# x and the column vectors transposed on the host; the first two convolution tiles taken from x before its division by the root

## What was changed

The host now hands over x with the meta tokens ahead of it already transposed (`x_t`, two halves of four channel blocks), and all column vectors as one array of columns (`cols_in`). VectorE multiplies the transposed x by `norm1_g` (`xg`), and the first two convolution tiles (`RAW`) multiply `xg`. ScalarE squares the transposed x, VectorE adds the eight blocks, one TensorE product with a matrix of ones sums over partitions and gives every partition the sums of all tokens, and ScalarE and VectorE make the row of reciprocal roots from it (`rstd_row`). `hnT` is `xg` times this row, on VectorE; the two tiles that used `xg` are multiplied by the row before their convolution. The transposes at the start are gone. The first weight block is loaded in two halves of 1 MB, the first of them ahead of the table of constants. x with tokens on partitions, used for the residual, is loaded later, ahead of block Z0. The small projection follows the third tile instead of the first.

```diff
--- before.py
+++ after.py
...
 PAIRS = HEADS // 2
 NB = {name: n for n, name in enumerate(BLOCKS)}
 RING = 5
-NORM_ORDER = (0, RT, 1)
-K_ORDER = (1, 0) + tuple(range(2, KD))
+RAW = 2
...
@@ -151,16 +148,18 @@
 
 
     early = ssmT.rearrange("p k t -> p (k t)")
-    xn = split(early[:, 0:3 * D], 3)
-    rows1 = early[:, 3 * D:3 * D + P]
-    rows2 = early[:, 3 * D + P:3 * D + 2 * P]
+    xT = split(early[:, 0:KD * T_ALL], KD)
+    early_rest = early[:, KD * T_ALL:]
+    xg = split(last_slot[:, 0:KD * T_ALL], KD)
+    start_rest = last_slot[:, KD * T_ALL:]
+    squares = [early_rest[:, 0:4 * T_ALL], start_rest[:, 0:4 * T_ALL]]
+    rstd_row, unscaled = start_rest[:, 4 * T_ALL:5 * T_ALL], split(start_rest[:, 5 * T_ALL:7 * T_ALL], RAW)
...
+    def conv_weights(j, k):
+        if j < 4:
+            return weights[:, SLOT:2 * SLOT].rearrange("p (h k c) -> p h k c", h=2, k=KD)[:, j // 2, k, P * (j % 2):P * (j % 2) + P]
+        return wslot(f"X{j // 4}")[:, k, P * (j % 4):P * (j % 4) + P]
+
...
@@ -338,17 +343,9 @@
     with block:
         @block.sync
         def _(sp):
-            for t in NORM_ORDER:
-                if t < RT:
-                    sp.dma_start(hrow[:, t, :], x[0, P * t:P * t + P, :]).then_inc(x_in[t], 16)
-                else:
-                    sp.dma_start(hmeta[0:N_META, :], meta_tokens).then_inc(x_in[t], 16)
-            sp.dma_start(rows1[96:120, :], conv_b[0].rearrange("(j p) -> j p", p=P)).then_inc(rows_in, 16)
-            sp.dma_start(rows1[120:128, :], norm1_g[0].rearrange("(j p) -> j p", p=P)).then_inc(rows_in, 16)
-            sp.dma_start(rows2[0:16, :], ssm_norm_g[0].rearrange("(j p) -> j p", p=P)).then_inc(rows_in, 16)
-            sp.dma_start(rows2[16:24, :], norm2_g[0].rearrange("(j p) -> j p", p=P)).then_inc(rows_in, 16)
-            for i, v in enumerate((dt_bias, a_log, d_skip)):
-                sp.dma_start(bc[:, i, :], v[0].partition_broadcast(P)).then_inc(vec_in, 16)
+            sp.dma_start(xT[:, 0:4, :], x_t[0].rearrange("p (k t) -> p k t", k=4)).then_inc(x_in[0], 16)
+            sp.dma_start(cols[:, :], cols_in).then_inc(rows_in, 16)
+            sp.dma_start(xT[:, 4:8, :], x_t[1].rearrange("p (k t) -> p k t", k=4)).then_inc(x_in[1], 16)
...
             lower, upper = slice(0, SLOT), slice(SLOT, 2 * SLOT)
             for n, name in enumerate(BLOCKS):
-                if name == "X0":
-                    sp.wait_ge(rows_in, 80)
...
+                if name == "Z0":
+                    sp.dma_start(hrow, x[0].rearrange("(t p) d -> p t d", p=P)).then_inc(hrow_in, 16)
                 if name == "S":
+                    sp.dma_start(weights[:, SLOT:SLOT + SLOT // 2], w_blocks[0, :, 0:SLOT // 2]).then_inc(x0_in, 16)
+                    sp.dma_start(const[:, :], const_dram[:, :]).then_inc(const_in, 16)
                     sp.dma_start(weights[:, 0:S_COLS], w_small).then_inc(slot_in[0], 16)
+                    sp.dma_start(bc.rearrange("p i h -> p (i h)"), heads_in).then_inc(vec_in, 16)
+                elif name == "X0":
+                    sp.dma_start(weights[:, SLOT + SLOT // 2:2 * SLOT], w_blocks[0, :, SLOT // 2:]).then_inc(slot_in[1], 16)
                 else:
                     at = n % RING * SLOT
                     sp.dma_start(weights[:, at:at + SLOT], w_blocks[n - 1]).then_inc(slot_in[n % RING], 16)
...
                 return pe.transpose(dst, src, ident[0:src.shape[0], 0:src.shape[0]])
 
-            pe.wait_ge(const_in, 16)
-            pe.wait_ge(rows_in, 80)
-            turn(bank(0)[:, 0:P], rows1)
-            turn(bank(0)[:, P:P + 24], rows2[0:24, :]).then_inc(cols_ps, 1)
-            pe.wait_ge(cols_ok, 1)
-            for i, t in enumerate(NORM_ORDER):
-                pe.wait_ge(xn_ok, i + 1)
-                for k in K_ORDER:
-                    mm = turn(bank(k)[:, real(t) if t < RT else slice(0, N_META)], xn[0:P if t < RT else N_META, t, P * k:P * k + P])
-                    if i == len(NORM_ORDER) - 1:
-                        mm.then_inc(xnT_ps, 1)
-
...
 
             for j in range(CONV_TILES):
-                name = f"X{j // 4}"
-                if j % 4 == 0:
-                    loaded(pe, name)
+                if j == 0:
+                    pe.wait_ge(x0_in, 16)
+                elif j == 2 or j % 4 == 0:
+                    loaded(pe, f"X{j // 4}")
                 if j >= 7:
                     pe.wait_ge(conv_ok, j - 6)
-                for i, k in enumerate(K_ORDER):
+                for k in range(KD):
                     if j == 0:
-                        pe.wait_ge(hnT_ok, i + 1)
-                    mm = pe.matmul(bank(1 + j % 7)[:, 0:T_ALL], wslot(name)[:, k, P * (j % 4):P * (j % 4) + P], hnT[:, k, :],
-                                   start=(i == 0), stop=(i == KD - 1))
+                        pe.wait_ge(xg_ok, k + 1)
+                    elif j == RAW:
+                        pe.wait_ge(hnT_ok, k + 1)
+                    mm = pe.matmul(bank(1 + j % 7)[:, 0:T_ALL], conv_weights(j, k), (xg if j < RAW else hnT)[:, k, :],
+                                   start=(k == 0), stop=(k == KD - 1))
                 mm.then_inc(conv_ps, 1)
                 if j == 0:
+                    pe.wait_ge(sums_ok, 4)
+                    pe.matmul(bank(0)[:, 0:T_ALL], ones, squares[0][:, 0:T_ALL], start=True, stop=True).then_inc(sums_ps, 1)
+                if j == RAW:
                     small_proj()
                 if j == 9:
 
+                    pe.wait_ge(const_in, 16)
                     pe.wait_ge(dt_dve, 3)
                     pe.wait_ge(small_ok, 1)
                     for t in range(3):
...
-            act_e.dma_start(const[:, :], const_dram[:, :]).then_inc(const_in, 16)
-            act_e.dma_start(rows1[0:96, :], conv_w[0].rearrange("w (j p) -> (w j) p", p=P)).then_inc(rows_in, 16)
-            act_e.wait_ge(zeroed, 2)
+            act_e.wait_ge(zeroed, 3)
             act_f(stat[:, 9:10], stat[:, 8:9], ACT.Sqrt)
-            for i, t in enumerate(NORM_ORDER):
-                n = P if t < RT else N_META
-                src = hrow[:, t, :] if t < RT else hmeta[0:n, :]
-                act_e.wait_ge(x_in[t], 16)
-                act_f(xn[0:n, t, :], src, ACT.Square, accum_out=stat[0:n, t:t + 1]).then_inc(sq1, 1)
-                act_e.wait_ge(sq1, i + 1)
-                act_f(stat[0:n, 3 + t:4 + t], stat[0:n, t:t + 1], ACT.Sqrt, scale=1.0 / D, bias=stat[0:n, 8:9]).then_inc(rstd1, 1)
+            for i in range(2):
+                act_e.wait_ge(x_in[i], 16)
+                act_f(squares[i], xT[:, 4 * i:4 * i + 4, :].rearrange("p k t -> p (k t)"), ACT.Square).then_inc(sq1, 1)
+            act_e.wait_ge(sums_ps, 1)
+            act_f(rstd_row, bank(0)[:, 0:T_ALL], ACT.Sqrt, scale=1.0 / D, bias=stat[:, 8:9]).then_inc(root1, 1)
             act_e.wait_ge(small_ps, 1)
             copy(small[:, 0:2, :].rearrange("p t c -> p (t c)"), bank(0)[:, 0:208])
             copy(small[0:N_META, 2, :], bank(0)[0:N_META, 208:312]).then_inc(small_ok, 1)
...
 
-            for i, t in enumerate(NORM_ORDER):
-                n = P if t < RT else N_META
-                src = hrow[:, t, :] if t < RT else hmeta[0:n, :]
-                dve.wait_ge(rstd1, i + 1)
-                link(V.reciprocal(stat[0:n, 3 + t:4 + t], stat[0:n, 3 + t:4 + t]))
-                V.tensor_scalar(xn[0:n, t, :], src, stat[0:n, 3 + t:4 + t], None, ALU.mult).then_inc(xn_ok, 1)
-            dve.wait_ge(cols_ps, 1)
-            V.tensor_copy(cols1[:, :], bank(0)[:, 0:P])
-            V.tensor_copy(cols2[:, :], bank(0)[:, P:P + 24]).then_inc(cols_ok, 1)
-            dve.wait_ge(cols_ok, 1)
-            for i, k in enumerate(K_ORDER):
-                dve.wait_ge(xnT_ps, i + 1)
-                V.tensor_scalar(hnT[:, k, :], bank(k)[:, 0:T_ALL], g1_col[k], None, ALU.mult).then_inc(hnT_ok, 1)
-
-            dve.wait_ge(small_ok, 1)
-            dve.wait_ge(vec_in, 48)
-            link(V.tensor_tensor(dt_x, small[:, :, 72:104], bc[:, 0, :].unsqueeze(1).broadcast_to([P, 3, 32]), ALU.add))
-            V.scalar_tensor_tensor(out=dt_n, in0=dt_x, scalar=-1.0, in1=dt_x, op0=ALU.mult, op1=ALU.min).then_inc(dt_dve, 1)
+            V.memset(ones, 1.0).then_inc(zeroed, 1)
+            dve.wait_ge(rows_in, 16)
+            for i in range(2):
+                dve.wait_ge(x_in[i], 16)
+                for k in range(4 * i, 4 * i + 4):
+                    V.tensor_scalar(xg[:, k, :], xT[:, k, :], g1_col[k], None, ALU.mult).then_inc(xg_ok, 1)
+            dve.wait_ge(sq1, 2)
+            for n in (4, 2, 1):
+                other = squares[1][:, 0:4 * T_ALL] if n == 4 else squares[0][:, n * T_ALL:2 * n * T_ALL]
+                V.tensor_tensor(squares[0][:, 0:n * T_ALL], squares[0][:, 0:n * T_ALL], other, ALU.add).then_inc(sums_ok, 2 if n == 1 else 1)
+                if n > 1:
+                    dve.wait_ge(sums_ok, 1 if n == 4 else 2)
+            dve.wait_ge(root1, 1)
+            V.reciprocal(rstd_row, rstd_row).then_inc(rstd1, 1)
+            dve.wait_ge(rstd1, 1)
```

(49 more changed lines are left out.)

## The program it belongs to

```python
def rms_norm(x, g):
    y = x * lax.rsqrt(jnp.mean(x * x, axis=-1, keepdims=True) + RMS_EPS)
    return y * g
...
h = jnp.concatenate([meta, x], axis=1)                  # 272 tokens
hn = rms_norm(h, norm1_g[layer])
proj = hn @ w_in
q, k, v, qi, ki, wi, z, xs, bm, cm, dt_raw, gate_raw = jnp.split(proj, split_points, axis=-1)
xbc = jnp.concatenate([xs, bm, cm], axis=-1)            # 3072 channels
xbc = lax.conv_general_dilated(xbc, conv_w, (1,), [(CONV_WIDTH - 1, 0)], feature_group_count=CONV_CH)
xbc = jax.nn.silu(xbc + conv_b)
dt = jax.nn.softplus(dt_raw + dt_bias)
...
h = h + hybrid_mixer(hn, ...)
h = h + moe_ffn(rms_norm(h, norm2_g[layer]), ...)
h = rms_norm(h, final_g)
return h[:, N_META:]
```

## The kernel as it stood

| | before |
|---|---|
| median of the runs | 1499.85 us |
| the profiled execution's own time | 1503.17 us |
| span of the profile | 1501.4 us |
| PE busy | 1409.6 us (94%) |
| DVE busy | 358.4 us (24%) |
| ACT busy | 226.1 us (15%) |
| POOL busy | 51.5 us (3%) |
| mean DMA rate over the span | 312 GB/s |

### Its profile

How to read it: one execution, slowest core, us unless ns; L and a number is a source line. 1 busy time by engine, 2 the same in 40 slices (tenths; PEclk the granted TensorE clock), 3 DMA queues, 4 the chain that set the end, 5 groups by cost and what they waited for, 6 DMA issues and landing times.

```text
span 1501.4 us, 15035 instructions
## 1 busy us (share of the span) xinstructions
PE 1409.6 (94%) x6108; PEld 603.5 (40%) x6108; DVE 358.4 (24%) x874; ACT 226.1 (15%) x461; POOL 51.5 (3%) x37
## 2 busy tenths in 40 slices
PE   6999999998999999999999999999999999999997
PEld 5886664444444453333333333333333333333332
DVE  3555672503320122121121111112111111211211
ACT  3113332113320021010010011001001100100101
POOL 0502310000000000000000000000000000000000
PEclk9999999999999999999999999999999999999998
DMA  9433113063228356999999999999999999999992
GB/s 350 159 124 113 56 57 112 1 265 122 70 104 329 147 217 266 433 433 433 431 432 430 433 429 430 432 433 433 431 432 430 432 428 431 432 433 430 430 384 114
DMA packets 22581, 468.52 MB, mean 312 GB/s; under 512 B 4012, under 2 KB 4164, under 8 KB 5364
## 3 DMA queue, kind: packets, MB, share of 16 engines
q1 hardware_dynamic: 22292, 467.21, 74.3%
q10 hardware_dynamic: 256, 0.85, 0.2%
HBM read 467.01 MB, written 1.05 MB: 312 GB/s over the span
## 4 chain that ended last, share of the span: by engine, by line
PE 60%; DMA 31%; DVE 4%; POOL 2%; ACT 2%; issue 1%; SPq 0%; POOLq 0%; DVEq 0%; ACTq 0%
DMA weights<-in_w_gate_up_dram 31%; PE ps L933 20%; PE ps L639 6%; PE ps L528 6%; PE ps L957 5%; PE ps L719 4%; PE ps L727 4%; PE ps L493 2%; PE ps L558 2%; PE ps L832 2%; PE ps L810 2%; PE ps L967 1%; PE ps L567 1%; ACT hnT L1022 1%; POOL arena L478 1%
## 5 line engine op out<-in xcount | busy, mean ns | idle before, releaser
L933 PE MATMUL ps<-weights,hnT 128*64 128x512 f32 x2000 | 440.5, 594 | 21.5 <-DMA weights<-in_w_gate_up_dram 21.5
L933 PEld LDWEIGHTS ps<-weights,hnT 128*64 128x64 f32 x2000 | 139.3, 137 | 318.1 <-issue 277.3
L957 PE MATMUL ps<-weights,hnT 128*64 128x512 f32 x1016 | 227.9, 601 | 7.7 <-ACT hnT L1022 7.7
L1022 ACT ACTIVATE hnT<-ps 128x512 f32<-128x512 f32 (+1 forms) x96 | 50.5, 526 | 807.2 <-PE ps L493 573.6
L1604 DVE TENSOR_SCALAR ssmT<-ps 128x512 f32<-128x512 f32 x32 | 22.1, 692 | 525.8 <-PE ps L933 525.8
L957 PEld LDWEIGHTS ps<-weights,hnT 128*64 128x64 f32 x1016 | 70.8, 138 | 145.3 <-issue 129.0
L639 PE MATMUL ps<-weights,hnT 128*128 128x512 f32 x224 | 98.0, 594 | 1.6 <-issue 1.6
L528 PE MATMUL ps<-hnT,weights 128*128 128x272 f32 x384 | 89.8, 396 | 0.0
L493 PE MATMUL ps<-const,ssmT 128*128 128x128 f32 (+1 forms) x346 | 54.7, 291 | 33.9 <-DVE ssmT L1611 21.1
L528 PEld LDWEIGHTS ps<-hnT,weights 128*128 128x128 f32 x384 | 73.6, 192 | 15.4 <-issue 0.2
L493 PEld LDWEIGHTS ps<-const,ssmT 128*128 128x128 f32 (+1 forms) x346 | 38.2, 146 | 89.5 <-DVE ssmT L1611 49.1
(11 more groups left out here) (203 smaller groups left out, 931.4 us busy)
## 6 DMA issues: line engine op xcount, KB each, us to landing
weights<-in_w_gate_up_dram SPq DMA_DIRECT2D x57, 4096.0 KB, 20.2
weights<-in_w_down_dram SPq DMA_DIRECT2D x30, 4096.0 KB, 20.2
weights<-in_w_blocks_dram SPq DMA_DIRECT2D x29, 2048.0 KB, 7.7
weights<-in_w_gate_up_dram SPq DMA_DIRECT2D x4, 3072.0 KB, 12.6
weights<-in_w_gate_up_dram SPq DMA_DIRECT2D x5, 2048.0 KB, 7.2
arena<-in_w_gate_up_dram SPq DMA_DIRECT2D x5, 1024.0 KB, 12.9
weights<-in_w_down_dram SPq DMA_DIRECT2D x2, 2048.0 KB, 9.1
weights<-in_w_down_dram SPq DMA_DIRECT2D x1, 3072.0 KB, 11.7
```

The source lines that it names most:

```text
L933: mm = pe.matmul(bank(4 + b)[64 * a:64 * a + 64, :], xe[:, 2 * (k % 4) + k // 4, :], w[:, FF * b + 512 * a:FF * b + 512 * a + 512], start= ...
L957: mm = pe.matmul(bank(7)[64 * c:64 * c + 64, :], actT[:, P * j + SLOTS * a:P * j + SLOTS * a + SLOTS], pair[kk % 2][:, 512 * c:512 * c + 5 ...
L1022: return nc.scalar.activation(o, i, ACT.Copy)
```

## On the chip

The kernel now needs 0.51% less time.

The changed kernel takes 1494.52 us, the median of 14 runs (1492.38 to 1498.15); the kernel before took 1503.94 us in 14 runs (1499.21 to 1505.96), more than the 1499.85 of the three runs known ahead. The ratio is 0.9949, with an interval of 0.9938 to 0.9960; times 1503.94 this is 7.7 us faster (6.0 to 9.3). The profiled execution has a span of 1490.6 us; with 1492.38 us it is the fastest of the 14.

The account below looks back on a forecast made before the run. TensorE was taken to set the pace without a gap from a first tile at 9.7 us; 7.2, 0.5, twice 3.7 and 5.1 us end at 29.9 against 34.84, a 5 us gain: 1495.0 us, range 1492.4 to 1498.8.

Parts of the forecast that it names:

- What bounds the start: Ahead of the first convolution tile: about 2.2 MB of x, columns and half a weight block end last; tile starts at 9.7 us.
- The first tile on an idle TensorE: First convolution tile: about twice 0.231 us an instruction throughout, so 7.2 us, ending at 16.9.
- The row of roots: Beside the second tile: row ready near 18.3 us, eight multiplications into hnT end near 22, no stall of TensorE.
- The front's sum: Three tiles, product with ones and small projection: done at 29.9 us against 34.84 before, a gain of 5 us.
- The rest shifts whole: After the front: all later work moves earlier unchanged, the experts' stage too, as its transfers start when the mixer releases slots.
- The time itself: Whole kernel: 1495.0 us, range 1492.4 to 1498.8; faster 0.74, same 0.18, slower 0.08.

## Afterwards

### Why the prediction was right in direction and size of the time, and where its sum was short

The main cause of the measured gain: TensorE sets the pace from the first convolution tile to the last, and the change lets it start at 10.30 us instead of 17.66. Of these 7.36 us, 1.09 go to a slower first tile (5.81 instead of 4.72) and 0.46 to the product with ones; the remaining 5.8 us are there at the end of the convolution (107.76 instead of 113.57). With the norm put ahead of the first tile again, and the host layout kept, that start moved to 14.15 us, the front (the time until three tiles and the small projection are done) kept only 2.9 us of the gain, and the kernel measured 0.9995 of the kernel before (0.9980 to 1.0009), against 0.9949 (0.9938 to 0.9960) for the whole change, each against the runs of before in its own series.

- **What bounds the start.** The prediction named the transfer of x, the columns and half of the first weight block, and put the first tile at 9.7 us. That transfer did end last, and the tile started at 10.30; the term was 0.6 us too small. The prediction took 209 GB/s for the first 5 us and 425 after them; the trace shows 198, then 308 up to 8 us and 399 up to 10 us.
- **The first tile on an idle TensorE.** Predicted 7.2 us, about twice the time of a later tile; measured 5.81. With 28 filler products keeping TensorE busy ahead of it, the same tile took 3.67 us, so an idle engine is the cause and costs 2.1 us here, but the prediction took 3.5. The duration differs from trace to trace: 6.81 us with the first tile held back to 16.0 us, and 4.72 and 5.40 us in two traces of the kernel before, where 4.83 us of transposes went ahead of it. The granted clock in the profile's rows read 1.00 during the tile, so the slow start is read from the tile's duration. The Trainium skill, page "TensorE: Matmul & The Clock Gate", section "Part 1: The HAM clock gate", calls this ramp run-variable; the 4.72 and 5.40 us of one and the same kernel agree.
- **The row of roots.** Predicted ready near 18.3 us and hnT near 22; the row was ready at 19.0 and hnT complete at 21.9, the third tile started at 20.24, and TensorE waited for neither. The reciprocal took 1.85 us for 128x272 elements where a product takes 0.44, a cost that the prediction doesn't name. The Trainium skill, page "VectorE: DVE Perf Modes", section "Walkthrough: the 8-slice pipeline in each mode", calls the reciprocal an iterative division; that it took longer than a product, here 4.2 times, agrees, but no run here shows that the division is the reason.
- **The front's sum.** Predicted to be done 5.0 us earlier; the trace shows 5.8 to 5.9 (28.98 against 34.84), as the first tile was 1.4 us cheaper than assumed and the start 0.6 us later.
- **The rest shifts whole.** For the work this held: the experts' stage took 891.0 us in the changed kernel and 891.4 and 891.2 in two traces of the kernel before, with the start of the stage 7 and 11 us apart. The traces of the changed kernel and of the one with the norm put first have the same clock in every stage, and there 3.0 us of front came out as 3.1 us of span. For the time it failed: the prediction had no term for the granted clock. The scan took 115.5 us at a clock of 1.00 and 118.3 to 120.1 at 0.97 and 0.96 with the same work on TensorE, and the last part after the experts' stage 35.6 us at 0.97 and 38.9 at 0.86. That is why the traces before and after differ by 10.8 us where the front gives 5.8.
- **The time itself.** 1495.0 us was predicted and 1494.52 measured, but most of that nearness is luck: the kernel before took 1503.94 us in 14 runs, not the 1499.85 of three runs from which 5 us were taken. The gain was 7.7 us (6.0 to 9.3), and the predicted 5 lies below this interval.

What of the remaining 2 us is due to the change stays open; it is of the size by which the kernel before itself differs between its two series (1503.94 us in 14 runs, 1501.65 in 29 later ones). The clock can be held equal by grouping runs of the same mean clock, which is known in steps of 0.001 (for the 14 earlier runs of before it isn't). Grouped so, the changed kernel's median spans lie 4.0 to 7.7 us below those of the 29 later runs of before (at 0.990: 1494.4 against 1502.1; at 0.993: 1491.65 against 1497.4; at 0.995: 1490.6 against 1494.8), in the mean of six levels 6.0, near the front's 5.8.

The same grouping brings the other kernels into line, though a level holds only one to seven runs. With the norm put first it gives 1.7 us (four levels) where the front is 2.9 earlier, with filler products ahead of the first tile 7.9 us (three levels) where it is 8.3 earlier, and with the first tile held back to 16.0 us 0.5 us (six levels) where it is 0.9 later. Without the grouping it was no gain, 4.8 us and 3.0 us. So at equal clock the time follows the front within about 1.4 us, and most of what departs from it goes with the clock. But the mean clock is not the same from kernel to kernel: with filler products it was 0.9888 in ten runs against 0.9921 in the changed kernel's 14, and the 2.4 us that they won at the front didn't show in the time. Whether the start decides how many stretches of half clock follow, and how, was not found.

### What to carry to other kernels

Where one engine runs without a gap from its first instruction, price a change at its start by that instruction's new start, what ends last ahead of it, and the work put into or taken out of the run; at equal clock the gain then passes through later stages that are fed as they free their buffers. A factor per token can be put behind a linear product, so that the product needn't wait for the norm; here that was worth about half of the front's gain, and the rest of the change (host layout, no transposes, order of the loads) the other half. Where a difference is about half a per cent or less, compare the granted clock by stage, and runs of equal mean clock, before a cause is given to it, and do not count on a front gain measured in one trace to show in full in the time.

### What the runs showed of the hardware

- Stretches of half clock fall into stages where TensorE is busy: between 129.2 and 132.6 us of the first trace of before it was busy for all 3.40 us at a mean granted clock of 0.55. A second trace of the same kernel had 1.00 there. Two other stretches, at 0.51 to 0.56 and starting between 348 and 360 us and between 553 and 565 us, are in all six traces.
- Keeping TensorE busy for 8.9 us ahead of the first tile made that tile 2.1 us shorter (3.67 against 5.81). The mean granted clock of these runs was lower (0.9888 in ten runs against 0.9921 in the changed kernel's 14); why was not found.
- The span is shorter at a higher mean clock: in the 29 later runs of the kernel before it was 1502.1 us at 0.990 and 1494.8 at 0.995.
- A reciprocal of 128x272 elements took 1.85 us on VectorE, a product of two such arrays 0.44.
